# A hybrid decoder layer: a narrower normalisation, loads moved ahead, and another order of the attention's steps

### What is the reference?

```python
sc = einsum(q, k) * ATT_SCALE                       # causal for the prompt, paged cache for the sample
p = softmax(sc, axis=-1)
o = einsum(p[:, :, 0] - lam * p[:, :, 1], v)
o_att = rmsnorm(o, g_subln) * (1.0 - lam_init)
...
mean = jnp.mean(y, axis=-1, keepdims=True)          # over the 64 elements of a recurrent head
var = jnp.mean(jnp.square(y - mean), axis=-1, keepdims=True)
y = (y - mean) * lax.rsqrt(var + GN_EPS)
y = (y * ln_x_w + ln_x_b + bonus) * g
mix = concatenate([o_att, y], axis=-1) @ w_o
```

### What does the change do?

The start loads of `attend` (first values, page table, sample's q, k and v, masks) and the constants of `finish_rows` are issued in `rwkv_scan`; the second head's queries and keys are loaded ahead of the sample's first keys. Splits for the next head come one step earlier. In steps 4, 8, ... the transposes stand in front of the scores, the sample's transposing product behind the values, and VectorE's combining between the two maxima. At the end of `attend` the sample's rows are normalised first and the last block of 128 rows by itself. In `finish_rows` the variances of the eight heads go to eight rows in each of three groups of 352 tokens, root and reciprocal are taken once on that 96x352 tile, and a second product spreads them to the heads; the shift by ln_x_b goes from GpSimd to ScalarE. The diff, cut to its core:

```diff
-            sp.dma_start(table[:], a["table"]).then_inc(Z["table_in"], 16)
-            load_v(0)
-            for j in range(3):
-                sp.dma_start(qkv[:, j], proj[j * HEADS:(j + 1) * HEADS, :, SEQ:T].rearrange("h p t -> p h t"))\
-                    .then_inc(Z["small_in"], 16)
-            sp.dma_start(mask[:], a["new_mask"]).then_inc(Z["small_in"], 16)
-            sp.dma_start(comb[:, 0:17], a["comb"]).then_inc(Z["small_in"], 16)
-            sp.wait_ge(Z["table_in"], 16)
+            load_qk(1)
             for g in range(3):
                 keys(0, g)
             values(0)
             for s in range(U + 3):
                 h, n = s // NQ, s // 4
-                if s % NQ == 0 and h + 1 < HEADS:
+                if s % NQ == 0 and 0 < h and h + 1 < HEADS:
...
-            store(HEADS - 1)
             sp.wait_ge(Z["out_kept"], 1)
...
             for s in range(U + 3):
                 n = s // 4
+                if s % 4 == 0 and 4 <= s < U + 2:
+                    turn(s - 2)
                 if s < U:
                     score(s)
                 if s % 4 == 3 and n < NB:
@@ -975,14 +966,14 @@
                     sample_values(n - 1)
                 if s < U and s % NQ == 1:
                     turn_v(s)
-                if 2 <= s < U + 2:
+                if s % 4 and 2 <= s < U + 2:
                     turn(s - 2)
-                if s % 4 == 0 and 1 <= n:
-                    sample_turn(n - 1)
                 if s % 4 == 2 and n < NB:
                     sample_scores(n, 1)
                 if s >= 3:
                     values(s - 3)
+                if s % 4 == 0 and 1 <= n:
+                    sample_turn(n - 1)
...
             turn_rows(HEADS - 1)
+            pe.wait_ge(S["normed"], HEADS + 1)
+            nc.tensor.transpose(pv[:, 0:P], orow[:, 1, NQ - 1, :], ident).then_inc(S["o_turned"], 1)
...
                 for c in range(2):
+                    if c and s % 4 == 0 and s >= 4:
+                        sample_combine(s // 4 - 1)
...
-                if s % 4 == 0 and 1 <= n:
-                    sample_combine(n - 1)
+                if s == U:
+                    sample_combine(NB - 1)
...
-                    low(s // NQ + 1, s % NQ - (NQ - 4))
-            norm_rows(HEADS - 1)
+                if NQ - 5 <= s % NQ < NQ - 1 and s // NQ + 1 < HEADS:
+                    low(s // NQ + 1, s % NQ - (NQ - 5))
+            dve.wait_ge(Z["rooted"], 1)
+            nc.vector.reciprocal(rms[:, 2], rms[:, 2]).then_inc(Z["o_inverted"], 1)
+            dve.wait_ge(Z["o_inverted"], 1)
             nc.vector.tensor_tensor(rows_out[:], rows_out[:], rms[:, 2].unsqueeze(2).broadcast_to([P, NB, P]),
                                     ALU.mult).then_inc(Z["normed"], 1)
...
-                if h < HEADS and NQ - 5 <= i < NQ - 1:
-                    if i == NQ - 5:
+                if h < HEADS and NQ - 6 <= i < NQ - 2:
+                    if i == NQ - 6:
                         act.wait_ge(S["qk_in"], h * 64)
                         if h >= 2:
                             act.wait_ge(S["scored"], (h - 1) * (2 * NQ))
-                    high(h, i - (NQ - 5))
+                    high(h, i - (NQ - 6))
 
...
+                if s == U + 1:
+                    act.wait_ge(Z["squared"], NB)
+                    nc.scalar.activation(rms[:, 2], rms[:, 2], ACT.Sqrt, bias=eps, scale=1.0 / P).then_inc(Z["rooted"], 1)
+                    root_rows(HEADS - 1)
...
+            for dst, src in early:
+                sp.dma_start(dst, src).then_inc(S["early_in"], 16)
+            sp.wait_ge(S["early_in"], 16 * len(early))
...
+            def var(p):
+                pe.wait_ge(S["squared"], p + 1)
+                for n in range(3):
+                    last = nc.tensor.matmul(pr[group(n), 0:T3], var_cols[:, p, :], sq[:, p % 2, n * T3:(n + 1) * T3],
+                                            start=(p == 0), stop=(p == NPAIR - 1), skip_group_check=True)
+                last.then_inc(S["var"], 1)
+
+            def spread(p):
+                if p >= 2:
+                    pe.wait_ge(S["scaled"], p - 1)
+                for n in range(3):
+                    last = nc.tensor.matmul(wide[p % 2][:, n, 0:T3], var_rows[group(n), p, :], rstd[group(n), :],
+                                            start=True, stop=True)
+                last.then_inc(S["spread"], 1)
+
             mean(0)
+            mean(1)
             for p in range(NPAIR):
-                if p + 1 < NPAIR:
-                    mean(p + 1)
-                pe.wait_ge(S["squared"], p + 1)
-                if p:
-                    pe.wait_ge(S["rooted"], p)
-                for n in range(3):
-                    last = nc.tensor.matmul(pq[:, n, 0:T3], blk64[:], sq[:, p % 2, n * T3:(n + 1) * T3], start=True, stop=True)
-                last.then_inc(S["var"], 1)
+                var(p)
+                if p + 2 < NPAIR:
+                    mean(p + 2)
+            pe.wait_ge(S["inverted"], 1)
+            pe.wait_ge(S["centred"], NPAIR)
+            for p in range(NPAIR):
+                spread(p)
...
-            def root(p):
-                act.wait_ge(S["var"], p + 1)
-                if p >= 2:
-                    act.wait_ge(S["divided"], p - 1)
-                nc.scalar.activation(part(sd[:, p % 2]), pq[:, :, 0:T3], ACT.Sqrt, bias=epsg).then_inc(S["rooted"], 1)
...
+            act.wait_ge(S["var"], NPAIR)
+            nc.scalar.activation(rstd[0:ROWS], pr[0:ROWS, 0:T3], ACT.Sqrt, bias=epsg[0:ROWS]).then_inc(S["rooted"], 1)
...
             def scale(p):
-                dve.wait_ge(S["rooted"], p + 1)
-                nc.vector.reciprocal(sd[:, p % 2], sd[:, p % 2]).then_inc(S["inverted"], 1)
-                dve.wait_ge(S["inverted"], p + 1)
-                tt(dev[:, p], dev[:, p], sd[:, p % 2], ALU.mult).then_inc(S["divided"], 1)
-                dve.wait_ge(S["divided"], p + 1)
+                dve.wait_ge(S["spread"], p + 1)
+                tt(part(dev[:, p]), part(dev[:, p]), wide[p % 2][:, :, 0:T3], ALU.mult).then_inc(S["scaled"], 1)
+                dve.wait_ge(S["scaled"], p + 1)
                 dve.wait_ge(S["shifted"], p + 1)
...
             centre(0)
             centre(1)
             o_low(0)
-            scale(0)
             centre(2)
             o_low(1)
-            scale(1)
             centre(3)
             o_low(2)
+            dve.wait_ge(S["rooted"], 1)
+            nc.vector.reciprocal(rstd[0:ROWS], rstd[0:ROWS]).then_inc(S["inverted"], 1)
+            o_low(3)
+            scale(0)
+            scale(1)
+            residue(0)
+            low(0)
             scale(2)
-            o_low(3)
+            residue(1)
+            low(1)
             scale(3)
-            for u in range(2):
-                dve.wait_ge(S["rounded"], u + 1)
-                tt(wl[:, u], raw[:, u], wh[:, u].bitcast(F32), ALU.subtract).then_inc(S["residued"], 1)
-            for p in range(NPAIR):
-                low(p)
-            dve.wait_ge(S["residued"], 2)
+            low(2)
+            low(3)
...
-            for p in range(NPAIR):
-                pool.wait_ge(bon_in[p], 16)
-                nc.gpsimd.tensor_scalar(BON[:, p], BON[:, p], param("ln_b", 4)[:, p:p + 1], None, ALU.add)\
-                    .then_inc(S["shifted"], 1)
...
+            early = [(vin[:], proj[2 * HEADS][:, 0:SEQ]), (table[:], a["table"])]
+            early += [(qkv[:, j], proj[j * HEADS:(j + 1) * HEADS, :, SEQ:T].rearrange("h p t -> p h t")) for j in range(3)]
+            early += [(mask[:], a["new_mask"]), (comb[:, 0:17], a["comb"]), (blk64[:], a["blockmean"]),
+                      (var_cols[:], a["var_cols"]), (var_rows[:], a["var_rows"])]
+            rwkv_scan(kit, NR, BK, ELC, Y, o["wkv_prompt"], o["ysd"], ident[:], proj, dup, qs, kh, kl, early)
...
+    var_cols = np.zeros((P, NPAIR, 32), np.float32)
+    var_rows = np.zeros((P, NPAIR, P), np.float32)
+    for p in range(NPAIR):
+        for h in range(2):
+            var_cols[h * C:(h + 1) * C, p, 2 * p + h] = 1 / C
+            var_rows[2 * p + h::32, p, h * C:(h + 1) * C] = 1.0
```

More of the change, by code:

```diff
@@ L708, in _, with attend @@
                 pool.wait_ge(prefetched, 16 * len(prefetch))
-def attend(kit, a, proj, oT, ident, identb, causal, lam, eps, g_subln, dup, qs, kh, kl):
+def attend(kit, a, proj, oT, ident, identb, causal, lam, eps, g_subln, dup, qs, kh, kl, table, qkv, mask, comb, vin):
     nc = kit.nc
@@ L723, in attend @@
     S = {n: kit.sem("ap_" + n) for n in names}
-    names = ("table_in", "small_in", "q_zeroed", "q_placed", "w_zeroed", "v_turned", "v_kept", "scored", "moved", "peaked",
-             "biased", "exped", "inverted", "scaled", "combined", "turned", "kept", "summed", "squared", "evacuated", "v_in", "normed",
+    names = ("q_zeroed", "q_placed", "w_zeroed", "v_turned", "v_kept", "scored", "moved", "peaked",
```

(167 more changed lines are left out.)

### Where does the old version spend its time?

One profiled execution on the slowest core, in us unless ns is written; L12 is line 12 of the kernel. 1 busy time (PEld: TensorE's weight loads), 2 busy tenths in 40 slices (PEclk: granted clock), 3 DMA queues, 4 the chain that ended last, 5 costly groups with the idle time before them and its releaser, 6 DMA issues.

```text
span 2062.0 us, 45942 instructions
## 1 busy us (share of the span) xinstructions
PE 1852.0 (90%) x19468; PEld 1752.3 (85%) x19468; DVE 1078.5 (52%) x1790; ACT 810.7 (39%) x1438; POOL 292.7 (14%) x292
## 2 busy tenths in 40 slices
PE   5999999699998588884397999999999999999996
PEld 5988888599997466662397999999999999999996
DVE  4355544345445455545736577553337766532654
ACT  4242323022232266652234554543335555432442
POOL 0011111059971000002100000000000000000000
PEclk9999999899999688886699999999999999999997
DMA  4233333530012677534133343323434422333442
GB/s 153 99 124 128 132 119 135 194 110 3 3 26 45 192 215 196 152 103 169 41 103 134 104 144 129 100 89 118 137 113 153 146 92 93 99 111 106 121 139 95
DMA packets 100140, 240.71 MB, mean 117 GB/s; under 512 B 14243, under 2 KB 18467, under 8 KB 99651
## 3 DMA queue, kind: packets, MB, share of 16 engines
q1 hardware_dynamic: 99362, 235.63, 35.9%
q10 hardware_dynamic: 576, 2.16, 0.3%
HBM read 189.54 MB, written 48.21 MB: 115 GB/s over the span
## 4 chain that ended last, share of the span: by engine, by line
PE 47%; DVE 2%; ACT 1%; issue 1%; DMA 0%; POOL 0%; SPq 0%; ACTq 0%; DVEq 0%
PE tl_acc L2096 45%; PE tl_ple L2096 1%; PE tl_wide L2070 0%; PE tl_wide L2061 0%; DVE tl_tmp L2369 0%; DVE tl_gated L2431 0%; DVE tl_gated L2434 0%; ACT tl_sq_e L2108 0%; ACT tl_wh L2245 0%; DVE tl_Y L2351 0%; DVE tl_Y L2342 0%; ACT tl_Hh L2214 0%; DVE tl_acc_e L2275 0%; DMA tl_xt<-dram_xT 0%; ACT tl_Y L2194 0%
## 5 line engine op out<-in xcount | busy, mean ns | idle before, releaser
L2096 PE MATMUL tl_acc<-tl_Hh,tl_wh 128*128 128x264 f32 x1536 | 438.5, 285 | 7.4 <-DVE tl_Hl L2373 7.4
L2096 PE MATMUL tl_acc<-tl_Hh,tl_wl 128*128 128x264 f32 x1536 | 438.1, 285 | 0.0
L2096 PE MATMUL tl_acc<-tl_Hl,tl_wh 128*128 128x264 f32 x1536 | 436.1, 284 | 0.0
L2415 DVE TENSOR_TENSOR tl_wl<-tl_raw,tl_wh 128x1024 fp32r<-128x1024 f32 (+2 forms) x182 | 206.0, 1132 | 418.7 <-ACT tl_wh L2245 418.5
L2245 ACT ACTIVATE tl_wh<-tl_raw 128x1024 fp32r<-128x1024 f32 (+2 forms) x182 | 178.9, 983 | 497.1 <-PE tl_acc L2096 455.9
L2096 PEld LDWEIGHTS tl_acc<-tl_Hh,tl_wh 128*128 128x128 f32 x1536 | 290.0, 189 | 8.7 <-DVE tl_Hl L2373 8.4
L2096 PEld LDWEIGHTS tl_acc<-tl_Hl,tl_wh 128*128 128x128 f32 x1536 | 290.3, 189 | 0.0
L2096 PEld LDWEIGHTS tl_acc<-tl_Hh,tl_wl 128*128 128x128 f32 x1536 | 290.1, 189 | 0.0
L2096 PE MATMUL tl_acc<-tl_Gl,tl_wh 128*128 128x264 f32 x704 | 200.4, 285 | 0.0
L2096 PE MATMUL tl_acc<-tl_Gh,tl_wl 128*128 128x264 f32 x704 | 200.3, 284 | 0.0
L2096 PE MATMUL tl_acc<-tl_Gh,tl_wh 128*128 128x264 f32 x704 | 200.1, 284 | 0.0
(11 more groups left out here) (360 smaller groups left out, 4458.2 us busy)
## 6 DMA issues: line engine op xcount, KB each, us to landing
tl_raw<-dram_w_up SPq DMA_DIRECT2D x88, 512.0 KB, 3.6
as_kT<-dram_k_pool SPq DMA_DIRECT2D x64, 256.0 KB, 3.1
as_vp<-dram_v_pool SPq DMA_DIRECT2D x64, 256.0 KB, 3.0
tl_raw<-dram_w_down SPq DMA_DIRECT2D x32, 448.0 KB, 3.4
dram_projT<-fr_cur SPq DMA_DIRECT2D x26, 528.0 KB, 2.9
fr_raw<-dram_w_in SPq DMA_DIRECT2D x52, 256.0 KB, 3.6
tl_raw<-dram_w_pg SPq DMA_DIRECT2D x32, 320.0 KB, 3.2
ap_dup<-dram_projT SPq DMA_DIRECT2D x16, 512.0 KB, 8.9
```

The lines of the kernel that those rows point to most:

```text
L2096: last = nc.tensor.matmul(out[:, n, 0:HP], w[:, u % 2, k, :], z, start=(begin and q == 0), stop=(end and q == 2))
L2415: tt(wl[:, u % 2, 0:kt], raw[:, u % 3, 0:kt], wh[:, u % 2, 0:kt].bitcast(F32), ALU.subtract).then_inc(S["residued"], 1)
```

### What were the times without the change?

| | us |
|---|---|
| median of 3 runs (2062.02 to 2070.59) | 2064.7 |
| the profiled execution: time / span | 2063.8 / 2062.0 |
| TensorE busy (PE) | 1852.0 |
| VectorE busy (DVE) | 1078.5 |
| ScalarE busy (ACT) | 810.7 |
| GpSimd busy (POOL) | 292.7 |

### What happened to the run time?

The edit saved 2.7% of the run time.

The changed kernel takes 2007.74 us (median of 4 runs, 2006.89 to 2013.03) against 2064.23 us before: a ratio of 0.9727 (95% interval 0.97 to 0.9754), 56.5 us less. The profiled execution, 2013.03 us, is the slowest of its four; its span is 2011.1 us, 50.9 us shorter than before.

| stretch | before, us | after, us | change |
|---|---|---|---|
| first score to end of the last value product | 246.5 | 224.7 | -21.9 |
| from there to the first mean | 18.3 | 8.4 | -9.9 |
| first mean to the next stage's first product | 68.9 | 47.2 | -21.7 |
| all before and behind | 1728.3 | 1730.9 | +2.5 |

A forecast was written before the change was run, and what follows sets the result against it. TensorE, busy 90% of the span, was taken as the bound, so gains come from its waits in attention and normalisation: 8 + 7 + 5 + 7.5 + 15 = 42.5 us, about 2022, stated as 2023 us, range 2009 to 2039.

The forecast's parts named there:

- The normalisation: Behind the attention: one reciprocal over a third of the columns replaces four of 6.75 us, but starts later; 15 us saved.
- The joint between attention and normalisation: TensorE's 9.46 us wait behind the attention: constant loaded early and sample's rows finished first save 7.5 us.
- The loads at the start of the attention moved ahead: First head's query split no longer waits, small loads are there already, sample's keys give back 7 us; 8 us saved.
- Splitting the next head one step earlier: In the attention: earlier split, remainder ahead of its use, takes 7 of TensorE's 12.2 us wait for key remainders.
- the new order: In the attention: the reordering fills part of TensorE's remaining waits, 5 us saved.
- The feared loss: Attention: ScalarE stalls 2 x 14.91 us, combining costs 2.9 us in eight groups; 53 us lost, 2075 us; slower 0.02.

### Why was the prediction too small?

The forecast was 2023 us (2009 to 2039); measured were 2007.7 us, 56.5 us less than before. The largest single cause is the normalisation: one narrow reciprocal in place of four wide ones took 21.7 us off its stretch in the traces, where 15 were forecast, and with the reciprocal alone made wide again the kernel took 2035.3 us. The attention gave 21.9 us, where 20 were forecast as waits that end; but only 13.0 us of them are waiting, and 9.0 us are the same matmuls at a higher clock. There the sample's transposing product behind the values, with its combining columns made between the two maxima, works together with the earlier splits: with these two moves alone undone the kernel took 2036.5 us, with the splits alone one step later again 2025.7 us. Of what the forecast lacked in the traces, 6.7 us lie in the normalisation, 2.4 in the joint ahead of it and 1.9 in the attention; 2.5 us were lost elsewhere.

- **The normalisation was to save 15 us: right mechanism, wrong size, 21.7 us.** This is the term that was most mis-sized. Of 24.7 us of arithmetic saved (27.0 to 2.35 us) the forecast kept 9.7 back for the later start of the one reciprocal and the work behind it. Measured, the way from first mean to first reciprocal grew by only 3.3 us (12.5 to 15.8), and from there to the next stage it shrank by 25.0 us (56.4 to 31.4). Putting the wide reciprocals back lengthened the stretch by 24.1 us, so they are the cause, not the order of the stage or the shift moved off GpSimd.
- **The joint between attention and normalisation was to save 7.5 us: 9.9 us.** The wait in front of the sample's transposes, whose rows are done first now, fell by 4.1 us, that in front of the first mean, whose constant is loaded early, by 4.4. No run undoes either alone.
- **The loads at the start of the attention moved ahead, 8 us: about right.** From the first score to the weighting of step 4 (VectorE's one instruction per step that forms the weights) the time fell from 41.9 to 34.5 us. With the loads early and the order of the steps undone it took 37.0 us, so a part belongs to the order; the loads alone were not undone. The loss on the sample's keys, estimated at 7 us, is there too, as a wait of 9.4 us.
- **Splitting the next head one step earlier, 7 us, and the new order, 5 us: here the mechanism failed, and the sum came out by luck.** Both were read as waits that TensorE would no longer have. From the weighting of step 4 to that of step 31 the time did shrink by 11.7 us (190.6 to 178.8), but neither part earns its term there by itself: with the old order and the early split it took 191.8 us, with the old split and the new order 190.1 us. And the transposes in front of the scores, meant to fill a wait, only trade it for another (21.9 us for the copy they need): with them behind the scores again the kernel took 2005.4 us, no slower.
- **What that step left out is the clock.** A table of waits counts idle time only. In the attention the same 1732 matmul records kept TensorE busy 193.3 us before, 184.2 after, 175.8 with the transposes put back, and 195.8 with the old split, whose idle time was that of the changed kernel. The granted clock between the weightings of steps 7 and 8, at the first change of head, was 0.58 before, 0.87 after, 0.50 with the old split and 1.00 with the transposes put back; 0.50 is 1.2 GHz, 1.00 is 2.4 GHz. The Trainium skill ("TensorE: Matmul & The Clock Gate", What's actually happening) says "the default state is throttled, and activity releases the throttle"; the traces agree in that these half-clock blocks come behind TensorE's waits. But the wait's length does not foretell theirs: behind 2.20 us the changed kernel ran 3 us at half clock, behind 2.21 us the one with the old split 13 us, 12.5 of them busy.
- **The feared loss did not come.** Combining between two maxima was to cost up to 2.9 us in each group, and the earlier splits to stall on their loads; ScalarE shows no wait in front of a query split, and undoing the combining together with the product's move made the kernel slower.

Open: why the earlier split is needed for the clock; the sample's moves were not tried with the old split and the transposes put back. Nor is it shown which of the sample's two moves, the product's or the combining's, does the work. The timed gain, 56.5 us, is 5.6 more than the two traces show, and the changed kernel's three other runs (2006.9 to 2008.0 us) have none. The first score came anywhere from 681 to 689 us in the traces, so a few us lie in stages ahead of the attention.

### What carries over to other kernels?

Look at the granted clock block by block beside the table of waits: with the old order a product waited 1.75 us for another engine and the block of 8.6 us behind it ran at 0.51; with the gap filled the block took 3.5 us at 1.00. Undo each move by itself, since here one of three earned nothing, and two changes that took 12 us off a stretch together took nothing off it apart. Where an operation is dear per element, compute it before a result is spread to all rows.

### What did the runs show of the hardware?

VectorE's reciprocal took 6.75 us on 128x1056 and 2.35 us on 96x352, a third of the columns, where a tensor product of 128x1056 took 1.26 us; it was no slower from PSUM (6.75 us). The narrow variance products show 0.79 us for six of 352 columns at 128x32, the wide means 2.04 us for six at 128x128, both at a granted clock of 1.00:

```profile
922.35 2.04 PE L1679 MATMUL rf_wide<-mixed,rf_blk 128*128 128x352 f32 x6
...
924.32 0.79 PE L1686 MATMUL rf_pr<-rf_sq,rf_cols 128*32 128x352 f32 x6
```
